# Moving one unit's key/query projection and attention between the stages of a two-layer decoder

**Profiler page.** How to read it: one execution, slowest core, us unless ns; L and a number is a source line. 1 busy time by engine, 2 the same in 40 slices (tenths; PEclk the granted TensorE clock), 3 DMA queues, 4 the chain that set the end, 5 groups by cost and what they waited for, 6 DMA issues and landing times.

```text
span 3163.1 us, 48676 instructions; the slowest of 8 cores (3135.8 to 3163.1 us)
## 1 busy us (share of the span) xinstructions
PE 2815.1 (89%) x16771; PEld 1416.3 (45%) x16771; DVE 1225.9 (39%) x2184; ACT 1099.8 (35%) x2041; POOL 1006.1 (32%) x1144
## 2 busy tenths in 40 slices
PE   2576599779999889999989899999999999987999
PEld 2464245334444445444434344444444444433453
DVE  4686146424343343410125444444444444432301
ACT  3433332332313332312144462626252535333120
POOL 2343363625525262614140120304040404024040
PEclk9787799989999999999999999999999999998999
DMA  9999487769768797755453434545453545353344
GB/s 142 161 141 177 134 240 222 197 191 244 201 186 226 215 242 201 226 160 199 167 185 142 160 132 150 181 136 196 143 196 137 193 140 187 129 169 94 100 134 137
DMA packets 170603, 546.68 MB, mean 173 GB/s; under 512 B 25244, under 2 KB 93116, under 8 KB 127804
## 3 DMA queue, kind: packets, MB, share of 16 engines
q1 hardware_dynamic: 114476, 498.21, 49.7%
q0 software_dynamic: 51152, 45.09, 11.7%
q10 hardware_dynamic: 4736, 0.26, 0.2%
HBM read 539.26 MB, written 96.14 MB: 201 GB/s over the span
## 4 chain that ended last, share of the span: by engine, by line
PE 76%; DMA 10%; DVE 4%; issue 3%; ACT 3%; POOL 2%; SPq 2%; DVEq 0%; ACTq 0%; POOLq 0%
PE bank L1322 26%; PE bank L1312 24%; PE bank L1332 6%; PE bank L1343 5%; PE bank L1353 4%; DMA W<-wup 3%; DMA xst<-xp 3%; PE bank L1381 1%; PE bank L1303 1%; DMA trb<-sTr 1%; PE bank L2247 1%; PE bank L1393 1%; PE bank L1251 1%; ACT HN L1479 1%; PE bank L1213 1%
## 5 line engine op out<-in xcount | busy, mean ns | idle before, releaser
L1312 PE MATMUL bank<-XT,W 128*128 128x512 bf16 x4096 | 957.4, 387 | 72.4 <-DMA W<-wup 25.7
L1322 PE MATMUL bank<-W,Hh 128*128 128x512 bf16 x4096 | 942.1, 383 | 3.6 <-DVE Otok L1821 3.3
L1935 POOL TENSOR_TENSOR Hh<-Hh 128x512 bf16<-128x512 bf16 x512 | 551.2, 1080 | 762.9 <-ACT Hh L1550 760.3
L1312 PEld LDWEIGHTS bank<-XT,W 128*128 128x128 bf16 x4096 | 390.8, 99 | 530.8 <-issue 127.3
L1322 PEld LDWEIGHTS bank<-W,Hh 128*128 128x128 bf16 x4096 | 388.9, 98 | 451.6 <-issue 35.5
L1550 ACT ACTIVATE Hh<-bank 128x512 bf16<-128x512 f32 x512 | 306.2, 598 | 701.6 <-PE bank L1312 699.9
L1805 DVE TENSOR_TENSOR scf<-bank,bias 128x512 f32<-128x512 f32 x248 | 160.3, 685 | 302.4 <-PE bank L1381 297.0
L1332 PE MATMUL bank<-W,XTg 128*128 128x512 bf16 x1024 | 231.5, 388 | 22.2 <-DVE HNt L1750 19.3
L1609 ACT ACTIVATE exb<-scf 128x512 bf16<-128x512 f32 x248 | 152.1, 628 | 242.4 <-DVE scf L1805 174.1
L1852 POOL TENSOR_SCALAR rstd<-ssq 128x4 f32<-128x4 f32 x24 | 5.5, 228 | 602.1 <-ACT HNt L1535 601.3
L1332 PEld LDWEIGHTS bank<-W,XTg 128*128 128x128 bf16 x1024 | 101.3, 100 | 149.6 <-issue 35.9
(11 more groups left out here) (366 smaller groups left out, 3023.3 us busy)
## 6 DMA issues: line engine op xcount, KB each, us to landing
W<-wup SPq DMA_DIRECT2D x128, 1024.0 KB, 6.7
W<-wdn SPq DMA_DIRECT2D x128, 1024.0 KB, 5.5
W<-wglu SPq DMA_DIRECT2D x32, 1024.0 KB, 7.3
W<-wkvq SPq DMA_DIRECT2D x27, 1024.0 KB, 5.0
wyb<-sWy SPq DMA_DIRECT2D x48, 384.0 KB, 9.0
wup<-w_up POOLq DMA_DIRECT2D x16, 1024.0 KB, 23.8
wdn<-w_down POOLq DMA_DIRECT2D x16, 1024.0 KB, 27.2
R<-xp SPq DMA_DIRECT2D x8, 2048.0 KB, 18.8
```

Source lines behind the costliest of these rows:

```text
L1312: ins = e.matmul(m.banks[b][:, 0:512], lhsT=W[:, kt, (ft % 4) * 128:(ft % 4 + 1) * 128], rhs=m.XT[:, kt, :], start=(kt == 0), stop=(kt == 7))
L1322: ins = e.matmul(m.banks[b][:, 0:512], lhsT=m.Hh[:, ft, r * 128:(r + 1) * 128], rhs=W[:, f, :], start=(ft == 0), stop=(ft == 31))
L1935: e.tensor_tensor(out=m.Hh[:, ft, :], in0=m.Hh[:, ft, :], in1=m.Hh[:, ft, :], op=ALU.mult).then_inc(*S["squared"].up((l, u, ft)))
```

**Timings so far.**

| | before |
|---|---|
| time, median of 3 runs | 3171.67 us (3168.18 to 3175.3) |
| profiled execution | 3164.73 us |
| its span, slowest core | 3163.1 us |
| spans of the cores | 3135.8 to 3163.1 us |
| TensorE matmul busy | 2815.1 us (89%) |
| VectorE, ScalarE, GpSimd busy | 1225.9, 1099.8, 1006.1 us |
| granted TensorE clock, by core | 0.955 to 0.960 |

**Reference program.**

```python
def sqrelu_mlp(x, w_up, w_down):
    return jnp.square(jax.nn.relu(x @ w_up)) @ w_down

for layer in range(DEPTH):                      # DEPTH = 2, D_MODEL = 1024, D_FF = 4096
    hn = rmsnorm(x, norm_mix[layer])
    if layer < N_A_LAYERS:
        y, hr, hi = s5_mixer(hn, ...)           # ends in the GLU
    else:
        q = rmsnorm((hn @ w_q[b]).reshape(bsz, length, N_HEADS, HEAD_DIM), q_norm[b])
        o = banded_prompt_attention(q, k_all, v_all, attn_sinks[b])   # window 128, 16 heads, 4 kv heads
        y = o.reshape(bsz, length, N_HEADS * HEAD_DIM) @ w_o[b]
    x = x + y
    x = x + sqrelu_mlp(rmsnorm(x, norm_ffn[layer]), w_up[layer], w_down[layer])
    if layer == N_A_LAYERS - 1:
        k_sh, v_sh = shared_kv(x, kv_norm, w_kv, k_norm)
```

**Change tried.** The reload of unit 0's residual (`rl`), the bias table and the value buffer's setup (`vp`), and the norm that feeds the keys and queries go from unit 7's up stage to unit 6's down stage; the projection (`kvq(0)`) follows directly, ahead of unit 7's up stage. Attention blocks 0 to 2 are spread over that up stage, block 3 over the down stage, with the next unit's norm in its second half. Before, all four blocks were spread over the down stage. One wait is added: the first sum of squares of the moved norm writes the scratch tile that the norm before it still transposes.

```diff
@@ plan
             else:
-                first += [("rl", 0)] + norm(2, 0)
-                second = self.attend(range(0, 4), (0, 4))
-                second = [("rl", 1)] + second[:24] + self.merge(second[24:56], norm(2, 1)) + second[56:]
+                first += self.attend(range(0, 3), (0, 4))
+                second = self.attend(range(3, 4), (0, 4))
+                second = [("rl", 1)] + second[:len(second) // 2] + self.merge(second[len(second) // 2:], norm(2, 1))
@@
             if u < 7:
                 spread(glu(u + 1), between)
                 second = self.merge(norm(0, u + 1), second[:16]) + second[16:]
-            else:
-                P.append(("vp",))
-                P.extend(kvq(0))
+            if u == 6:
+                second = [("rl", 0), ("vp",)] + second + norm(2, 0)
             if u == 2:
                 self.spread_tiles(P, down(0, u, 0) + down(0, u, 1), second, 4, lambda k: ("sdn", 0, k // 4, k % 4))
                 P.append(("srs",))
             else:
                 spread(down(0, u, 0) + down(0, u, 1), second)
+            if u == 6:
+                P.extend(kvq(0))
@@ act_ss
         else:
             w.wait_ge(*S["r_loaded%d" % ((u + 2) % 3)].at((1, u)))
+            if u == 0:
+                w.wait_ge(*S["n_turned"].at((0, 7, 3)))
```

**After the run.** Run time went down by 0.66%.

| | before | after |
|---|---|---|
| time, median of 8 runs | 3171.94 us | 3152.32 us |
| ratio after / before, 95% interval | | 0.9934 [0.9913, 0.9955] |
| the same in us of 3172 | | -20.9 [-27.6, -14.3] |
| profiled execution | 3164.73 us | 3157.15 us |
| its spans, all cores | 3135.8 to 3163.1 us | 3110.7 to 3155.6 us |

The kernel is faster. The medians are over all eight runs, of which one before and two after lay in a slower state of the chip (3344 us; 3567 and 3594 us), while the ratio is of the others. The two values of TensorE's busy time can't be compared: the profile after holds 16468 matmul records and the one before 16771, so some are missing. The spans of the two profiled executions differ less than the medians, because the part ahead of the change, whose steps are the same in both, took 1504.6 us before and 1519.3 after (median of the cores).

What follows compares the result with a forecast made beforehand. The prediction took TensorE to bound the kernel around the change, except in unit 7's up stage, which waited for a load. It summed -12.1 - 2.4 + 2.5 = -12 us, so 3171.7 - 12 = 3159.7, forecast 3160 us, between 3151 and 3169.

Steps and rivals of the forecast that it cites:

- The load was waited for, and early it is free: Unit 7's up stage: the load of unit 0's residual takes 14.30 us and stalls it; issued a stage earlier, it lands in time.
- 12.1 us of idle time and 2.4 of low clock: Unit 7's up stage: 72.80 - 60.68 = 12.1 us idle goes, and 2.4 us from the 0.70 clock after the wait.
- 2.9 us between the last transposes and the projection: Between the norm's last transposes and the key/query projection: a short wait, put at 3 us, moves with them.
- The attention's move charged with 2.5 us: Three of four attention blocks leave a down stage 4.5 us idle for unit 7's up stage: a cost of 2.5 us.
- TensorE is the limit of nearly all that follows, so the gain reaches the end: Behind the changed stages: TensorE limits nearly everything, so the whole -12 us should reach the end.
- Nothing else changes behind the projection: Behind the projection: not stated in the prediction, whose sum has no term for a change there.
- The way to the other side, a weight tile that comes late: Unit 6's down stage: 4 MB sharing the queue delay a weight tile, some 20 us, giving 3180 us; slower had chance 0.05.

**Why the prediction came out as it did.**

The forecast was 3160 us, -12 us, in a range of 3151 to 3169, and faster. The kernel took 3152.3 us against 3171.9, a ratio of 0.9934 [0.9913, 0.9955], which is -20.9 us with an interval of -27.6 to -14.3. So the direction held and the time lies in the range, near its fast edge, but the gain forecast lies outside the interval. Of the terms one was too large, one had the wrong sign, and one part of the gain was not in the sum. By the stages, which give -23.0 us in all, the sum had 5.9 us too much for the load and missed 16.9 us elsewhere (8.2 for the attention, 1.0 for the earlier norm, 7.7 behind it). That errors of both signs were added is luck, and it kept the time in the range.

The measured outcome has three causes of like size. First, the wait for unit 0's residual is gone: with that one load issued a stage earlier and nothing else changed, the four stages from unit 6's down stage to the output projection fell from 225.5 to 216.9 us. Second, attention spread over an up and a down stage costs less than in the down stage alone: the changed kernel with all four blocks put back in the down stage took 215.9 us for the four stages, with the blocks spread 210.2; 4.5 us of this lie in unit 7's up and down stage, the rest in the projection's clock, which the steps don't explain. Third, layer 1's light steps sit in other PSUM banks: the kernel before with only those banks changed took 1411.2 us from the first output projection to the end, 1416.2 without; the changed kernel with the old banks took 1418.1, and 1408.5 with its own. These come to -8.6, -5.7 and -5.0 to -9.6 us; with about -1.0 for the earlier norm and projection (unit 6's down and unit 7's up stage together 117.7 us against 118.6), the sum is -20 to -25 us, and -20.9 were measured.

**The load was waited for, and early it is free.** Right. The prediction said that the load of unit 0's residual, issued inside unit 7's up stage, holds the stage up: ScalarE stands on the first sum of squares, and so the relu evictions behind it stop and the two up banks stay full. With the load moved, the wait of TensorE for the relu (5.6 us on core 3) is gone, and the load lands 10.7 us after its issue, a whole stage before it is read.

**Its size, 12.1 us of idle time and 2.4 of low clock.** Too large: the load alone brought 9.2 us in the up stage. The 12.1 us were all that the stage's stretch had beyond TensorE's busy time on one core, 1. There the stage fell from 70.3 us to the 59.8 that all cores take with the load moved, 10.5 us with the clock's share in it. The gap of the wait was 8.65 us from weight load to weight load, and TensorE's waits in the stage are

```profile
PE bank L1312 <- ACT Hh L1550: 8.1, 1, 8.1
PE bank L1312 <- DVE XT L1745: 1.4, 1, 1.4
```

The same stretch held 2.9 us between the last transposes and the projection, which the prediction itself said would only move (2.7 us of waiting in the changed kernel), and the wait for the inputs at its head, 1.4 us, which stayed as well. An idle sum of a stage is not the wait in it. It is also a difference with a modelled number in it. The Trainium skill, "Perfetto Trace Analysis", section "Tensor Engine Instruction (MATMUL, LD_WEIGHTS)", says that the profiler estimates the end of a TensorE instruction and does not observe it. The trace agrees so far that matmuls with 0.216 us between their starts (8 of them in 1.73 us) are listed at 0.38 us each. The core counted too: the stage took 66.5 to 70.3 us on the eight cores, and the one read was the longest.

**The attention's move charged with 2.5 us.** The wrong sign: it brought 4.5 us, 5.7 with the clock of the projection. The prediction compared the down stage's idle time, 4.5 us, with the 9.9 us of layer 1's first up stage, which carries three blocks. But of those 9.9 us 3.9 are the stage's own inputs at its head, which the prediction saw, and 2.1 the bank at its end, which it did not; neither comes with the attention. The waits for the copy of the keys, which do, are 3.9 us. In the real up stage TensorE has only 1.3 us without work. And the down stage's idle time was not a base that remains: it was waits before score steps (2.5 us for the copy of the keys, 2.4 us for a bank held by the next norm), and they go when its blocks go. On the one core where the two stages gained 6.1 us, 1.7 of them are the clock: with the blocks together the down stage had a granted clock of 0.98, in the changed kernel 1.00.

**TensorE is the limit of nearly all that follows, so the gain reaches the end.** Right for what it says. From layer 1's second up stage to its fifth down stage all stages have the same length to 0.1 us in both kernels.

**Nothing else changes behind the projection.** This was assumed without a word, and it cost a third of the gain, 7.7 us, nearly as much as the attention. 1.7 us of it are the clock in unit 1's key/query projection, which the bank comparisons leave as it was; the rest goes with the banks. The steps and their order are the same there, but the allocator hands out banks by last use, and a different history ahead gives different banks behind. With the old ones the last value product of layer 1's first up stage lies in the bank of the following projection's first step, and TensorE waits 2.1 us for VectorE to normalise it (2.3 us from load to load, 0.03 with the new ones). A like pair cost 3.3 us at the end of the up stage that carries the sample's attention, but the down stage behind it was about 2.3 us longer with the new banks (50.7 and 50.8 us against 48.4 to 48.7). The diff doesn't show any of this; a comparison of the two lists of steps with their banks does. The Trainium skill, "PSUM — Partial Sum Buffer", section "PSUM bank collisions raise a hardware error", says to guard PSUM by bank and quadrant, by bank alone being the simple version, and not by address. This kernel waits by bank, whatever columns the two steps use; what such a wait costs here the trace shows, 2.1 us. That a step on other columns of the same bank would collide, no run here tests.

**The way to the other side, a weight tile that comes late.** The prediction named as its rival that the residual and the bias table, 4 MB, delay a tile of the down weights on the queue that they share. It did come, but small: 2.6 us of waiting on one core, 0.7 and 0.4 on two more, none on the other five. With the residual alone moved, 2 MB, no core waited and the stage took 58.8 us on all eight; with both moved, two more kernels with the same steps there waited 0.6 us at most. On the worst core the stage took 66.7 us in place of 62.4. The 20 us named for it were far from it.

What stays open: the two comparisons of banks give 5.0 and 9.6 us for the same exchange. 2.0 to 2.3 and 0.9 us of it are seen in the medians of two stages (the first up stage and the last key/query projection of layer 1), in every comparison of old and new banks; the remainder lies in the up stage with the sample's steps, which took 113.8 to 120.5 us over the six kernels (medians) and also waits for weight tiles and cached values. The value of that part was not isolated, and each kernel's stages were read from one execution. Nor do the whole times settle it: with only the banks changed the kernel before gained 12 us, more than the 5.0 that its stages show, and the changed kernel with the old banks has a median of 3153.3 us. Nor was the key copy's wait separated from the norm's bank by a run of its own; the two are told apart by the trace alone.

**What to carry to other kernels.**

When a transfer's wait is read from a chain, take the gap in front of the one instruction that waited for it, on several cores, and not the stage's span less its busy time: the rest of that idle time has other owners and may stay. Light work that needs banks and another engine's copy is cheapest where its share of the stage is small; spreading it thinner can remove the waits of both stages at once. And where banks or buffers are handed out by last use, any change of order moves the assignment of everything behind it: compare the assignments first, and give the last light step of a stage a bank that the next stage's first heavy steps don't need.

**What the runs showed of the hardware that was not expected.**

The lengths of stages that no transfer disturbs and whose clock stays full repeat to 0.1 us over cores and kernels (65.2 us for layer 1's second up stage on all eight cores, before and after), so single profiles resolve a difference of 2 us in a stage that the total time, with an interval of about 7 us to each side, does not.

TensorE was granted its full clock, 2.4 GHz, in nearly all dense stretches from unit 6's down stage on, and 1.2 GHz for a few microseconds behind waits: in the four stages 10.2 us of low clock before (median of the cores), 0.0 after, 3.4 with the load alone moved. The same code had it or not: the changed kernel and its copy with the old banks in layer 1 do not differ ahead of the output projection, and on core 3 the projection took 20.6 us at a clock of 1.00 in one and 22.2 at 0.92 in the other. So a microsecond of idle time can cost more than itself, and whether it does changes between executions. The Trainium skill, "TensorE: Matmul & The Clock Gate", section "What's actually happening", names these two states, half and full rate; the profiles before and after show just these two.

The profiles of the four experiments show a third value, on cores 0 to 3 alone, in pieces of a few microseconds, 29 to 52 us in all on each of these cores, nearly all of it ahead of the part that the change touches. With the load alone moved, on core 0 (start:end, us, busy time of TensorE, its weight loads, VectorE, ScalarE and GpSimd, clock, DMA share, GB/s):

```profile
408.20:414.60 6.40, 6.16 (x30) 2.65 (x28) 3.79 (x4) 2.41 (x5) 5.79 (x6) 0.81 0.98 310
```

Only one such piece, of 4.0 us on cores 0 and 1 of the kernel before with the new banks, lies in the four stages.
